# Four late-modulation units loaded into a spare slot and summed between the steps of head 0; two last slots gathered in halves instead of four

## What was changed

Modulation units 0 to 3 get a slot of their own, laid over the first 2,048 columns of `weights`, which only receive weights when head 0 is weighed. They stand earlier in the plan, between the query units. The silu of `c_row` on ScalarE moves ahead of the loop over heads. On VectorE the sum of unit 0 comes before the last low parts, units 1 and 2 between the two key blocks of head 0 and before the turning of the queries, and unit 3 behind it; for head 1, units 4 and 5 are summed ahead of the first convolution step instead of behind the weighing. In `peer`, `SPLIT` goes from 4 to 2: slots 124 and 125 are gathered as whole rows, and only 126 and 127 in halves.

```diff
     RAWS, MORE, HALVES = 3, 2, 4
-
-    def __init__(self, nc, p, parts, plan, token_scale):
+    ASIDE = [("mod", n) for n in range(4)]
+    ASIDE_SLOT = RAWS + MORE
+
+    def __init__(self, nc, p, parts, plan, token_scale, weights):
         self.nc, self.token_scale = nc, token_scale
         self.numbers = [number for (_, number), _, _ in plan]
         self.units, self.kinds = [unit for _, unit, _ in plan], [kind for _, _, kind in plan]
         self.index = {name: n for n, (name, _, _) in enumerate(plan)}
         self.raw = [p.sb(f"st_raw{b}", [P, UNIT]) for b in range(self.RAWS)]
+        self.raw += [None] * self.MORE + [weights[:, b * UNIT:(b + 1) * UNIT] for b in range(self.MORE)]
 
         self.slot, self.former, self.nth_there = [], [], []
-        holds = [None] * self.RAWS
+        holds, last_in = [None] * self.RAWS, {}
         for n in range(len(plan)):
             if n in (self.index[MIX_ORDER[0]] + self.RAWS, self.index[WEIGHTS_DONE]):
                 holds += [None] * self.MORE
-            b = min(range(len(holds)), key=lambda b: -1 if holds[b] is None else holds[b])
+            aside = plan[n][0] in self.ASIDE
+            b = self.ASIDE_SLOT if aside else min(range(len(holds)), key=lambda b: -1 if holds[b] is None else holds[b])
             self.slot.append(b)
-            self.former.append(holds[b])
+            self.former.append(last_in.get(b))
             self.nth_there.append(self.slot.count(b))
-            holds[b] = n
+            last_in[b] = n
+            if not aside:
+                holds[b] = n
 
         self.hi = [parts.sb(f"st_hi{b}", [P, UNIT // 2], F32R) for b in range(self.HALVES)]
         self.lo = [parts.sb(f"st_lo{b}", [P, UNIT // 2], F32R) for b in range(self.HALVES)]
@@ -128,10 +134,10 @@
         self.low = [p.sem("st_low_pool"), p.sem("st_low_dve")]
         self.pe_read, self.dve_read = p.sem("st_pe_read"), p.sem("st_dve_read")
 
-    def extend(self, p, weights):
-
-        self.raw += [p.sb(f"st_raw{self.RAWS + b}", [P, UNIT]) for b in range(self.MORE)]
-        self.raw += [weights[:, b * UNIT:(b + 1) * UNIT] for b in range(self.MORE)]
+    def extend(self, p):
+
+        for b in range(self.RAWS, self.RAWS + self.MORE):
+            self.raw[b] = p.sb(f"st_raw{b}", [P, UNIT])
 
     def is_split(self, n):
         return self.kinds[n] in ("split", "both", "tokens")
@@ -236,7 +242,7 @@
 def plan_units(a):
 
     sources = {"k": ("w_k", "both"), "q": ("w_q", "pe"), "glu": ("w_glu", "pe"), "mod": ("w_mod_late", "dve")}
-    order = [("k", 0), ("glu", 0)] + run_of("q", 0, HEADS - 1) + [("glu", 1), ("k", 1)] + run_of("mod", 0, 3)
+    order = [("k", 0), ("glu", 0), ("q", 0), ("mod", 0), ("q", 1), ("q", 2), ("mod", 1), ("q", 3), ("mod", 2), ("glu", 1), ("mod", 3), ("k", 1)]
     for h in range(1, HEADS):
         if h > 1:
             order += [("k", h)]
@@ -560,6 +566,8 @@
             for g in range(KT, 2 * KT, 2):
                 context_value(g)
             roots[2].on_scalar(act)
+            act.wait_ge(c_row_loaded, 16)
+            s.activation(c_row[:], c_row[:], ACT.Silu).then_inc(c_row_ready, 1)
             for h in range(HEADS):
 
                 stream.wait_read(act, unit["k", h])
@@ -580,8 +588,6 @@
                     act.wait_ge(lg_ready, 1)
                 decays(h)
                 if h == 0:
-                    act.wait_ge(c_row_loaded, 16)
-                    s.activation(c_row[:], c_row[:], ACT.Silu).then_inc(c_row_ready, 1)
                     for b in range(2):
                         copy_q(b)
                 else:
@@ -770,6 +776,8 @@
             for g in range(KT + 1, 2 * KT, 2):
                 context_value(g)
             scale(2)
+            dve.wait_ge(c_row_ready, 1)
+            sum_mod(0)
             for g in range(2 * KT, 3 * KT):
                 low_part(g)
             dve.wait_ge(turn_loaded, 16)
@@ -777,27 +785,29 @@
             for h in range(HEADS):
                 if h == 0:
                     turn_keys(0, 0)
+                    sum_mod(1)
+                    sum_mod(2)
                     rotate_own()
+                    sum_mod(3)
                     turn_keys(0, 1)
                     stream.split_low(v, dve, unit["k", 1], 1)
-                    dve.wait_ge(c_row_ready, 1)
-                    for n in range(4):
-                        sum_mod(n)
                     continue
-                if h:
-
-                    dve.wait_ge(glu_used, 2 * h)
-                    step(h, 0)
-
-                    weigh(h - 1)
+                if h == 1:
+                    sum_mod(4)
+                    sum_mod(5)
+
+                dve.wait_ge(glu_used, 2 * h)
+                step(h, 0)
+
+                weigh(h - 1)
+                if h > 1:
                     sum_mod(4 * h)
                     sum_mod(4 * h + 1)
-                    step(h, 1)
+                step(h, 1)
                 turn_keys(h, 0)
                 sum_mod(4 * h + 2)
                 sum_mod(4 * h + 3)
-                if h:
-                    step(h, 2)
+                step(h, 2)
                 turn_keys(h, 1)
                 if h + 1 < HEADS:
                     stream.split_low(v, dve, unit["k", h + 1], 1)
@@ -1497,7 +1507,7 @@
 
     RING = 12
     DIAGONALS = 4
-    SPLIT = 4
+    SPLIT = 2
     PARTS = 15
     ASKS = 8
     LEADS = 2
@@ -1834,11 +1844,11 @@
         slots = Pool(nc, keep)
         with ExitStack() as mixer:
             q = Pool(nc, mixer)
-            stream = Stream(nc, slots, q, plan_units(a), rstd)
+            flat = weights[:].rearrange("p h t n -> p (h t n)")
+            stream = Stream(nc, slots, q, plan_units(a), rstd, flat)
             own = q.sb("own", [P, KT, WIN])
 
 
-            flat = weights[:].rearrange("p h t n -> p (h t n)")
             last = (HEADS - 1) * TILES * P
             q_own, q_t = flat[:, 2 * D:3 * D], flat[:, last:last + D]
             tokens = mixer.enter_context(ExitStack())
@@ -1855,7 +1865,7 @@
             attend(nc, a, stream, ones[:], ident[:], c_silu, c_row, mod_space, h_hi, h_lo, h_ctx, rstd, own, branch, weights, q_own, q_t, late, cols)
             tokens.close()
             r = Pool(nc, keep, "right")
-            stream.extend(r, flat)
+            stream.extend(r)
             lat1, h2 = r.sb("lat1", [P, D]), r.sb("h2", [P, D])
             h2_t = r.sb("h2_t", [P, KT, P])
             keys, keys_loaded = r.sb("keys", [P, SIDES, N_KEYS]), r.sem("keys_loaded")
```

## The program it belongs to

```python
mod_lat = (jax.nn.silu(c) @ w_mod[layer] + b_mod[layer])[:, None, :]
sh1, sc1, g1, sh2, sc2, g2 = jnp.split(mod_lat, N_MOD, axis=-1)
hc = _modulate(_rms_norm(cx, gain[0]), csh1, csc1)
st_f, st_b = _context_states(hc, w_in[layer], log_gamma)
h = _modulate(_rms_norm(lat, gain[0]), sh1, sc1)
y = _mixer(h, *mixer_w, rope, st_f, st_b)      # retention with rotary q and k, GLU and convolution, gates
lat = lat + g1 * _rms_norm(y, gain[1])
h = _modulate(_rms_norm(lat, gain[2]), sh2, sc2)
lat = lat + g2 * _rms_norm(_peer(h, *peer_w), gain[3])
...
# _peer, for a block of 128 tokens: 8 heads choose 16 of 16,384 experts each
g = jax.nn.softmax(best, axis=-1)
act = jax.nn.gelu(jnp.einsum('thkd,td->thk', expert_u[experts], xb))
return jnp.einsum('thk,thkd->td', g * act, expert_v[experts])
```

## Where the time went without the edit

| | before |
|---|---|
| median of 3 runs | 862.22 us (860.94 to 862.53) |
| the profiled execution's own time | 860.27 us |
| its span on the slowest core | 858.5 us (others from 848.4) |
| busy: PE, VectorE, ScalarE, GpSimd | 682.7, 573.8, 213.9, 214.3 us |
| granted TensorE clock, mean of the core | 0.97 |
| sum_mod, one instruction (L696), x32 | mean 1648 ns, 51.2 us |
| latent-key matmul (L277), x128 | mean 403 ns |
| slices 23 to 39 of memory traffic (of 40) | 328 to 349 GB/s, and 116 in the very last |

### One profiled run, no edit

How to read it: one execution, slowest core, us unless ns; L and a number is a source line. 1 busy time by engine, 2 the same in 40 slices (tenths; PEclk the granted TensorE clock), 3 DMA queues, 4 the chain that set the end, 5 groups by cost and what they waited for, 6 DMA issues and landing times. The chain is left out here.

```text
span 858.5 us, 7927 instructions; the slowest of 8 cores (848.4 to 858.5 us)
## 1 busy us (share of the span) xinstructions
PE 682.7 (80%) x2656; PEld 424.9 (49%) x2656; DVE 573.8 (67%) x1400; ACT 213.9 (25%) x411; POOL 214.3 (25%) x187
## 2 busy tenths in 40 slices
PE   5999995899999999999875777768676766766664
PEld 1268895788885787877562423223232422222221
DVE  1265259989895858789659575766666676655553
ACT  2365301202124521597411111102020201000001
POOL 0010320626251000000016342423343343333410
PEclk9999998899999999999986999999999999999998
DMA  8993647546466941799949999999999999999992
GB/s 258 346 311 119 196 152 240 208 174 231 159 246 182 337 194 50 231 318 345 353 174 301 344 344 343 328 335 349 343 333 335 342 348 329 339 342 345 333 342 116
DMA packets 37497, 236.36 MB, mean 275 GB/s; under 512 B 6224, under 2 KB 6608, under 8 KB 10960
## 3 DMA queue, kind: packets, MB, share of 16 engines
q0 software_dynamic: 19008, 134.23, 45.6%
q1 hardware_dynamic: 17296, 96.38, 33.0%
q10 hardware_dynamic: 1152, 5.24, 1.8%
HBM read 235.29 MB, written 0.54 MB: 275 GB/s over the span
## 5 line engine op out<-in xcount | busy, mean ns | idle before, releaser
L1819 PE MATMUL pr_acc<-pr_row,pr_diagonal 128*128 128x512 f32 x512 | 255.1, 627 | 125.2 <-DVE pr_diagonal L1756 121.1
L1605 POOL DMA_INDIRECT pr_row<-in_experts,pr_expert x124 | 135.1, 1089 | 403.6 <-PE pr_acc L1819 210.1
L1819 PEld LDWEIGHTS pr_acc<-pr_row,pr_diagonal 128*128 128x128 f32 x512 | 89.3, 192 | 287.2 <-DVE pr_diagonal L1756 214.7
L1746 DVE SCALAR_TENSOR_TENSOR pr_row<-pr_row,h 128x1024 f32<-128x1024 f32 x128 | 156.7, 1224 | 99.4 <-DMA pr_row<-in_experts,pr_expert 99.1
L1589 ACT ACTIVATE pr_acts<-pr_dots 128x1 f32<-128x1 f32 x128 | 25.9, 202 | 305.6 <-DVE pr_row L1746 305.5
L1756 DVE TENSOR_SCALAR pr_diagonal<-ident,pr_acts,pr_gates 128x128 f32<-128x128 f32 x128 | 50.0, 390 | 35.7 <-ACT pr_acts L1589 35.5
L356 DVE SCALAR_TENSOR_TENSOR conv<-padded,taps,conv 128x128 f32<-128x128 f32 x240 | 69.9, 367 | 0.0
L276 PE MATMUL at_k_bank<-h_hi,st_hi 128*128 128x512 f32 x128 | 53.4, 417 | 6.9 <-DVE at_tmp L675 5.8
L696 DVE SCALAR_TENSOR_TENSOR st_raw<-st_raw,c_row 128x1024 f32<-128x1024 f32 x32 | 51.2, 1648 | 9.7 <-DMA st_raw<-in_w_mod_late 9.7
L277 PE MATMUL at_k_bank<-h_lo,st_hi 128*128 128x512 f32 x128 | 51.5, 403 | 0.0
L278 PE MATMUL at_k_bank<-h_hi,st_lo 128*128 128x512 f32 x128 | 51.5, 402 | 0.0
(11 more groups left out here) (296 smaller groups left out, 986.6 us busy)
## 6 DMA issues: line engine op xcount, KB each, us to landing
st_raw<-in_w_mod_late SPq DMA_DIRECT2D x16, 1024.0 KB, 6.9
mod_space<-in_w_mod SPq DMA_DIRECT2D x8, 1024.0 KB, 16.5
st_raw<-in_w_glu SPq DMA_DIRECT2D x8, 1024.0 KB, 6.8
st_raw<-in_w_query SPq DMA_DIRECT2D x5, 1024.0 KB, 15.6
st_raw<-in_w_k SPq DMA_DIRECT2D x4, 1024.0 KB, 6.0
st_raw<-in_w_q SPq DMA_DIRECT2D x4, 1024.0 KB, 6.1
st_raw<-in_w_g SPq DMA_DIRECT2D x4, 1024.0 KB, 6.3
st_raw<-in_w_gate_b SPq DMA_DIRECT2D x4, 1024.0 KB, 16.6
```

The source lines that it names most:

```text
L1605: nc.gpsimd.indirect_dma_start(rows[at % RING], None, a["experts"], bass.IndirectOffsetOnAxis(ap=expert[:, ORDER[at]:ORDER[at] + 1], axis= ...
L1746: v.scalar_tensor_tensor(out=u, in0=u, scalar=1.0, in1=h2[:], op0=ALU.mult, op1=ALU.mult, accum_out=dots[:, slot:slot + 1]).then_inc(dotte ...
L1819: nc.tensor.matmul(acc[half][:], diagonal[at % DIAGONALS][:], rows[at % RING][:, D + half * HALF:D + (half + 1) * HALF], start=(at == 0), ...
```

## Measured

Change in run time: -1.1%.

| | before | after |
|---|---|---|
| median | 861.58 us (4 runs, 860.05 to 862.53) | 852.01 us (4 runs, 848.75 to 854.25) |
| ratio | | 0.9887, 95% interval 0.9867 to 0.9906 |
| span of the slowest core, profiled execution | 858.5 us | 849.8 us |
| middle core (median of the eight spans) | 854.9 us | 843.6 us |

The kernel is 9.6 us faster.

What follows compares the result with a forecast made beforehand. The prediction took TensorE to bound the attention stage, stalled twice by late VectorE sums. Its terms summed as 862.2 - 10.7 - 4.5 + 1.5 - 3 = 845.5 us; it forecast 846 us, range 841 to 852.

Steps and rivals of the forecast that it cites:

- The main cause: Attention stage: VectorE sums modulation units 0 to 3 late, after head 0's keys; moved into gaps, keys turn near 135, not 149.
- one root: Attention stage: TensorE's waits of 4.9 and 5.8 us both come from VectorE's late sums over modulation units 0 to 3.
- The terms for the head of the stage: Attention stage: 10.7 us saved from two waits, 4.5 us from low-clock work, against 1.5 us lost before head 0's scores.
- The sum: Whole kernel: 862.2 - 10.7 - 4.5 + 1.5 - 3 = 845.5 us.
- the two waits: Attention stage: TensorE's waits for glu unit 2 and turned keys go, 4.9 + 5.8 = 10.7 us saved.
- the work at a low clock behind them: Glu matmuls and the matmuls after the second stall return to their usual pace, 2.1 + 2.4 = 4.5 us saved.
- 1.5 us lost before: Before head 0's scores: key unit 1 issued later, sums of units 2 and 3 press on turning; 1.5 us allowed.
- The step that failed: After the two stalls: the savings of 10.7 and 4.5 us, less 1.5, count in full in the kernel's time.
- The gather stage: Between attention and the tail: it keeps its pace and starts earlier.
- The tail: End of kernel: with two slots split, half the 8.69 us block of 16 matmuls is done earlier, 3 us saved.
- The forecast's way to a slower kernel: In-order load queue holds key unit 1 back, head 0's scores come over 15 us late, about 865 us; chance slower 0.03.

## Review

### Why the prediction was right in direction and about 6 us too low

The forecast was 846 us, 15.6 us below the 861.58 measured before; measured were 852.01 us, a gain of 9.6 us (ratio 0.9887, interval 0.9867 to 0.9906), at the very upper end of the range of 841 to 852 us. Below, the middle core is the median of the eight cores in the profiled executions, unless more executions are named.

**The main cause was named rightly.** VectorE's sums of modulation units 0 to 3 stood behind the keys of head 0 and made VectorE late in head 1. Moved into time in which VectorE had nothing to do, and given loads that hold up no other unit, they let the first turned keys of head 1 (the start of the last instruction that turns them) come at 139.0 instead of 150.2 us (median of eight cores), 11.2 us earlier where some 14 were forecast. The attention stage then ends 9.5 us earlier (glu unit 7 starts at 243.6 instead of 253.1). With only the gathers' split put back to four slots, the kernel still took 0.9891 of the time before, so nearly all of the gain in the kernel's time is made in the attention stage. The sums had to move together with their loads: with the early sums, but their units in the three common slots, the one execution with all cores at full clock took 868.34 us, beside 866.51 of the kernel before on the same chip. The slot of their own with the sums left late was not run; that an earlier load gains nothing while VectorE is late speaks against it.

**TensorE's 4.9 us wait for glu unit 2 and its 5.8 us wait for turned keys were rightly put down to one root.** In the kernel before, with the load of glu unit 2 alone issued earlier, at 119 instead of 132 us, TensorE waited 10.2 us in one piece for the turned keys, which came when they had come before, and the kernel was 0.2% slower (1.0023, interval 1.0007 to 1.0038). The early load alone is worth nothing.

**The terms for the head of the stage held as far as glu unit 3.** The sum had 10.7 us for the two waits and 4.5 for the work at a low clock behind them, less 1.5 us lost before. There the lead is 12.0 us against 13.7 forecast. The cost before head 1 was 2.6 us instead of 1.5: on each core TensorE stood once or twice more, 0.5 to 1.4 us at a time, for context columns or for query units loaded beside the new units (0.8 to 2.5 us in all), and VectorE turned the queries 2.9 to 7.0 us later, for which TensorE waited another 0.8 us on two cores.

**The step that failed was to carry this lead on unchanged through head 1.** Right behind, 2.8 us of it are lost: 12.0 us ahead at glu unit 3, 9.2 us ahead at the scores of head 1. VectorE had become the engine that binds there, and the forecast had not asked what its work in head 1 costs. TensorE waited 2.9 us for the second turned keys of head 1, and its clock then fell to half for 3.4 us on each of the eight cores. In the kernel before, TensorE waited 1.3 to 2.0 us there on three cores and not at all on five. With the sums of units 6 and 7 cut to an eighth in the changed kernel, the wait and the low clock went, and the stage ended 4.1 us earlier.

**A part of the change works against the rest.** The forecast passed over the move of the sums of units 4 and 5 ahead of the first convolution step of head 1. With them put back behind the weighing, and all else as changed, glu unit 7 started at 239.2 and 240.3 us in two runs, against 243.6 and 243.4 with the move (medians of cores at full clock, two to eight to a run). The likely reason: in the changed kernel the 20 convolution taps ahead of the second turned keys meet GpSimd's rotation of keys and its split of a key unit and take 10.15 to 12.8 us; in the other order they took 5.6 to 8.1. On one chip the cores at full clock ended at 842.2 us with the sums back (median of 10) and at 849.6 with the move (12). What this is worth in the time of the slowest core was not settled.

**The gather stage kept its pace, as forecast.** From the first gather to the last bytes it took 406.7 us before and 406.4 after on the middle core. Between the end of attention and the first gather 0.8 us are lost; the cause stays open.

**The tail gave 2.5 us instead of 3 on a middle core, and less on the slowest.** From the last gathered bytes to the end the middle core took 14.5 us before and 12.0 after, because 8 matmuls (3.69 us on the slowest core) close the sum instead of 16 (8.69). With the split of two slots alone in the kernel before, the same 12.0 us were seen, and the kernel took 0.9984 of the time (0.9971 to 0.9997). With only the split put back in the changed kernel, the stretch was 15.1 us and the middle core ended at 848.0 us (3 executions) against 843.6 with the whole change (4), though the slowest core hardly showed it. So on the middle core some 4 of 12 us hang on the split, more than the stretch alone explains; where the rest arises stays open.

**The sum was made for one core, and the slowest of eight sets the time.** The middle core gained 9.5 + 2.5 us, less 0.8 and rounding, 11.3 us; the slowest gained 8.7 in the profiled executions. The slowest stood 3.6 us above the middle before and 6.2 after. On the slowest after, core 1, the trace shows three waits for turned keys (6.1 us) where core 2 has one (2.9 us), and one more period at half clock near 209 us; its last glu matmul starts at 253.7 us, against 247.9 on the middle core. That only this core waited again at 209 us (2.45 us) was not explained. In the other three executions timed, core 3, 2 and 3 was the slowest, so core 1 is one case and not the rule. Of the 7.1 us between the 16.7 that the forecast's terms add up to and the 9.6 measured, 1.7 were missing by glu unit 3, 2.8 went in head 1, 0.8 ahead of the gathers and 0.5 in the tail; the rest lies between the middle core and the slowest.

The forecast's way to a slower kernel was that the load queue, which issues in order, holds key unit 1 back behind the loads of the spare slot. That was real but small: on core 2 the unit was issued at 100.2 instead of 92.3 us, some 8 us later as forecast, and the scores of head 0 started 2.6 us later on the middle core and not 15.

### What to carry to other kernels

When two engines' waits follow each other, look for the one engine that is late and move its work into its own idle time; taking away the wait that shows first only lengthens the second, here from 5.8 to 10.2 us. Moving work ahead needs its load ahead too: the same early sums through the common slots, whose loads wait for a reader, ran at about the time of before (868.34 beside 866.51 us, one execution each). After a saving, read again which engine binds in the next stage, and add for the slowest of all cores and not for one.

### What the runs showed of the hardware

VectorE instructions with two SBUF inputs slow down beside GpSimd, or slow GpSimd down. In the changed kernel one sum instruction took 1.22 us alone and another 3.41 us beside a GpSimd operation of 3.38 us. All 240 taps of core 2, shortest, median and longest duration:

```profile
L362 DVE SCALAR_TENSOR_TENSOR conv<-padded,taps,conv x240: 334/347/2459, 121.5 to 323.6; 128x128 f32<-128x128 f32 x120
```

The tap of 2,459 ns started 0.1 us behind GpSimd's split of 2.42 us at 150.68 and ended 0.15 us behind it. In the kernel before, the split that falls among the taps of head 1 took GpSimd 2.4 to 2.6 us on four cores, and there one tap took 2.5 us; on the other four the split took 4.9 to 5.5 us, and no tap took longer than 1 us. The Trainium skill, in "SBUF — State Buffer", section "Who interferes with whom", says that VectorE instructions with two SBUF inputs contend with GpSimd instructions that read SBUF, and that the issue order decides who blocks. On the contention the traces agree: the taps have two such inputs, and one tap was held for the whole of the 2.42 us. That the order decides cannot be read from their start times: in the kernel before each of the eight splits began while a tap was running, and the next tap started 0.04 to 0.23 us behind the split where it was held, and 0.01 to 0.22 us behind it where it ran its usual 0.34 us and the split was stretched.

On all eight cores of the changed kernel TensorE stood for 2.9 us, and its clock was granted at half (1.2 of 2.4 GHz) for 3.4 us from a moment between 158.1 and 162.5 us; on core 1 the 32 context-key matmuls then took 8.90 us, against 7.1 at the full clock. Shorter waits were followed by such a period too, of 2.45 us on core 1 near 209 us and of 1.9 and 2.0 us on cores 0 and 1 of the kernel before near 171 us; behind the waits of 1.3 and 1.7 us on its core 2 the clock stayed full.
